# A hybrid decoder layer on eight cores: x transposed on TensorE, split casts, a reordered fill, the sample work in one step, and a tail in column halves

**Profiler page.** How to read it: one execution, slowest core, us unless ns; L and a number is a source line. 1 busy time by engine, 2 the same in 40 slices (tenths; PEclk the granted TensorE clock), 3 DMA queues, 4 the chain that set the end, 5 groups by cost and what they waited for, 6 DMA issues and landing times.

```text
span 511.3 us, 8025 instructions; the slowest of 8 cores (505.1 to 511.3 us)
## 1 busy us (share of the span) xinstructions
PE 426.2 (83%) x2521; PEld 206.5 (40%) x2521; DVE 287.1 (56%) x584; ACT 237.4 (46%) x310; POOL 262.5 (51%) x337
## 2 busy tenths in 40 slices
PE   0657978998899799887688979999999999999545
PEld 0223434443444444444343434444444545444211
DVE  0454777668464748444357474647474757575241
ACT  0253847674453636472431532736355554545220
POOL 1435434952467464667637475465564736353300
PEclk9977989999999999999798989999999999999777
DMA  7999799955744035358326932130403020101001
GB/s 194 321 323 297 244 266 313 318 192 181 234 159 145 0 96 192 127 167 259 110 82 167 291 100 103 42 116 31 144 2 134 2 82 1 42 1 42 21 41 42
DMA packets 49757, 71.90 MB, mean 141 GB/s; under 512 B 3172, under 2 KB 32652, under 8 KB 49716
## 3 DMA queue, kind: packets, MB, share of 16 engines
q1 hardware_dynamic: 49716, 71.39, 44.4%
HBM read 57.75 MB, written 13.63 MB: 140 GB/s over the span
## 4 chain that ended last, share of the span: by engine, by line
PE 56%; DMA 13%; issue 9%; ACT 8%; DVE 6%; POOL 5%; SPq 1%; POOLq 0%; DVEq 0%; ACTq 0%
PE ps_z L627 25%; PE ps_g L900 12%; PE ps_g L864 9%; DMA s_stage<-w_in 8%; PE ps_g L913 2%; ACT s_qk L748 2%; DMA s_stage<-w_out 2%; DMA s_stage<-st 2%; ACT s_tmp L680 1%; PE ps_t L887 1%; ACT s_win L485 1%; DMA s_pst<-pT 1%; POOL s_tmp L732 1%; ACT L680 1%; PE ps_g L975 1%
## 5 line engine op out<-in xcount | busy, mean ns | idle before, releaser
L627 PE MATMUL ps_z<-s_win,s_xt 128*128 128x512 bf16 x952 | 237.2, 396 | 26.2 <-POOL s_xt L582 12.2
L627 PEld LDWEIGHTS ps_z<-s_win,s_xt 128*128 128x128 bf16 x952 | 91.5, 101 | 132.4 <-issue 47.0
L900 PE MATMUL ps_g<-s_wgate,s_xt 128*128 128x512 bf16 x272 | 66.0, 399 | 2.3 <-ACT s_xt L890 1.3
L864 PE MATMUL ps_g<-s_wout,s_xt 128*128 128x512 bf16 x272 | 62.2, 382 | 1.5 <-DVE s_ba L874 1.0
L874 DVE SCALAR_TENSOR_TENSOR s_ba<-ps_g,s_stat,s_gpost 128x1024 f32<-128x1024 f32 x17 | 21.8, 1284 | 61.7 <-POOL s_stat L871 61.6
L917 DVE SCALAR_TENSOR_TENSOR s_ba<-s_ba,ps_g 128x1024 f32<-128x1024 f32 x17 | 20.8, 1221 | 44.0 <-ACT s_ba L904 41.6
L904 ACT ACTIVATE s_ba<-ps_g 128x1024 f32<-128x1024 f32 x17 | 17.4, 1024 | 59.8 <-PE ps_g L900 56.9
L900 PEld LDWEIGHTS ps_g<-s_wgate,s_xt 128*128 128x128 bf16 x272 | 27.3, 102 | 37.0 <-issue 9.5
L652 POOL TENSOR_TENSOR s_kr<-s_tmp 128x512 bf16<-128x512 f32 x16 | 27.1, 1695 | 27.7 <-DVE s_tmp L644 27.7
L864 PEld LDWEIGHTS ps_g<-s_wout,s_xt 128*128 128x128 bf16 x272 | 26.5, 99 | 33.9 <-issue 3.8
L684 POOL TENSOR_SCALAR s_stat<-s_stat 128x1 f32<-128x1 f32 x17 | 7.3, 430 | 56.3 <-DVE s_stat L683 56.2
(11 more groups left out here) (114 smaller groups left out, 714.3 us busy)
## 6 DMA issues: line engine op xcount, KB each, us to landing
s_stage<-w_in SPq DMA_DIRECT2D x22, 512.0 KB, 9.2
s_x<-x SPq DMA_DIRECT2D x17, 512.0 KB, 3.7
yp<-s_x SPq DMA_DIRECT2D x16, 512.0 KB, 2.7
s_xst<-xT SPq DMA_DIRECT2D x13, 512.0 KB
s_stage<-st SPq DMA_DIRECT2D x20, 256.0 KB, 5.0
s_stage<-w_out SPq DMA_DIRECT2D x7, 512.0 KB, 7.2
s_xst<-w_in SPq DMA_DIRECT2D x6, 512.0 KB
s_stage<-w_gate SPq DMA_DIRECT2D x6, 512.0 KB, 8.6
```

The lines of the kernel that those rows point to most:

```text
L627: m = e.matmul(out=zb, lhsT=c.A[:, k, :], rhs=win[:, k, nb * 512:(nb + 1) * 512], start=(k == 0), stop=(k == 7))
L864: m = e.matmul(out=gbank(g0 + n), lhsT=c.A[:, k, :], rhs=wout[:, k, n * 512:(n + 1) * 512], start=(k == 0), stop=(k == 7))
L900: m = e.matmul(out=gbank(g0 + n), lhsT=c.A[:, k, :], rhs=wgate[:, k, n * 512:(n + 1) * 512], start=(k == 0), stop=(k == 7))
```

**Old kernel.**

- time, median of 3: 516.82 us
- profiled execution: time, span of its slowest core: 512.86 us, 511.3 us
- spans of the 8 cores: 505.1 to 511.3 us
- busy: PE, DVE, ACT, POOL: 83%, 56%, 46%, 51%
- PE busy and granted clock, first 20 us: 6.31 us, 1.00
- PE busy and granted clock, 100 to 120 us: 17.90 us, 1.00
- PE busy and granted clock, 350 to 400 us: 47.98 us, 1.00
- fp32 128x128 matmuls of s_out (L961), mean of 8: 357 ns

**Task.**

```python
z = rms_norm(x, g_pre) @ w_in            # 7 blocks of 512: su sv sg rq rk rv rg
a = silu(sg) * (gelu(su) * (W_s @ layer_norm(gelu(sv)) + b_s))   # W_s lower triangular 128x128 per group
q, k = rotary(rq), rotary(rk) * DK ** -0.5
# retention, chunk by chunk, 4 heads, S is 128x128 per head
o = (q k^T * decay) v + w_q * (q S);   S = gamma ** c * S + (w_kv * k)^T v
b = silu(rg) * group_norm(o)
x = x + rms_norm([a, b] @ w_out, g_post)
y = x + sigmoid(x @ w_gate) * (p @ w_ple)
# outputs: y of prompt and sample, the new S of both, the normalised sv rows of the sample
```

**Change tried.** Five parts. (1) For the first four tiles xT is no longer loaded: x is loaded once, ahead of or between the first weights, transposed in fp32 on TensorE (xtr) and cast to bf16 as it leaves PSUM, half on VectorE and half on ScalarE. (2) The two halves of a w_in chunk are cast on VectorE and ScalarE, where one engine had both. (3) In the fill block 6 (rg) is loaded and multiplied ahead of block 2 (sg), and scores are made earlier. (4) All 16 s_inter of the sample tile stand in its own step, spread over it, and q is transposed apart from k so that they can begin early; s_upd writes bank 4 where it wrote bank 3, and stands in three places of each step behind. (5) Behind the last step the gate and ple of the last but one tile stand ahead of the last mixtr, and the last tile has its own function, tail, which makes out, norm, transposes, gate, tanh and store in halves of 512 columns. In every step zsg stands ahead of scores and zrg ahead of uo.

```diff
         def w_chunk(nb, c):
             src = w_in.rearrange("(k p) n -> p k n", p=128)[:, 2 * c:2 * c + 2, nb * 512:(nb + 1) * 512]
             i = stage_load(src, (2, 512))
-            eng = "dve" if wn[0] % 2 == 0 else "act"
-            wn[0] += 1
+            both = []
             for kk in range(2):
+                eng = ("dve", "act")[kk]
                 k = 2 * c + kk
...
-                stg_last[i] = j
+                both.append(j)
+            stg_last[i] = both
...
+        def xtr(pos):
+            c = T(pos)
+            g0 = 2 * (pos % 2)
+            gx = GG[:, g0 * 512:(g0 + 2) * 512].rearrange("p (k n) -> p k n", k=8)
+            BG = [PB("G%d" % (g0 + n), (pos, "xt")) for n in range(2)]
+            for n in range(2):
+                def f(e, n=n):
+                    for k in range(4 * n, 4 * n + 4):
+                        m = e.transpose(out=gx[:, k, :], in_=c.X[:, k * 128:(k + 1) * 128], identity=cfs("ident"))
+                    return m
+                A("pe", f, reads=[Bs(c, "X"), B("cfi")], writes=[BG[n]], cost=4 * 0.11)
+            A("dve", lambda e: e.tensor_copy(out=c.A[:, 0:4, :], in_=gx[:, 0:4, :]), reads=[BG[0]], writes=[Bs(c, "A")], cost=0.67)
+            A("act", lambda e: e.activation(out=c.A[:, 4:8, :], in_=gx[:, 4:8, :], func=AF.Copy), reads=[BG[1]], writes=[Bs(c, "A")],
+              cost=0.6, join=True)
...
+        def qtr(pos):
+            c = T(pos)
+
+            def f(e):
+                for h in range(4):
+                    m = e.transpose(out=PTv[:, h, :], in_=c.QR[:, h * 128:(h + 1) * 128], identity=identb[:])
+                return m
+            A("pe", f, reads=[Bs(c, "QR"), B("identb")], writes=[PB("PT", (pos, "q"))], cost=4 * mm(128))
+            A("act", lambda e: e.activation(out=c.QK[:, 0:4, :], in_=PTv[:, 0:4, :], func=AF.Copy),
+              reads=[PB("PT", (pos, "q"))], writes=[Bs(c, "QT")], cost=c_act(512))
...
+        def tail(pos):
+            c = T(pos)
+            ms2a = stat[c.s][:, 61:62]
+            ssqb = stat[c.s][:, 62:63]
+            bt, BT = ba((pos, "d"))
+            th, BTH = ba((pos, "th"))
+
+            def users(b):
+                return b[0].w + b[0].r
+            ub_, ut_, ux_ = users(BT), users(BTH), users(Bs(c, "X"))
+            hbt = [B("tbt0"), B("tbt1")]
+            hth = [B("tth0"), B("tth1")]
+            hx = [B("tx0"), B("tx1")]
+            for n in range(2):
+                zb, BZ = zbank(n)
+                tg = (BZ[0], (pos, "out"))
+
+                def f(e, n=n, zb=zb):
+                    for k in range(8):
+                        m = e.matmul(out=zb, lhsT=c.A[:, k, :], rhs=wout[:, k, n * 512:(n + 1) * 512], start=(k == 0), stop=(k == 7))
+                    return m
+                A("pe", f, reads=[B("A_%d" % c.s, ("mix", pos))] + [B("wout%d" % k) for k in range(8)], writes=[tg], cost=8 * mm(512))
+                sq = c.ssq2 if n == 0 else ssqb
+                A("act", lambda e, n=n, zb=zb, sq=sq: e.activation(out=c.QK[:, 4 * n:4 * n + 4, :].rearrange("p k n -> p (k n)"), in_=zb,
+                                                                   func=AF.Square, accum_out=sq),
+                  reads=[tg], writes=[B("QT_%d" % c.s if n == 0 else "KT_%d" % c.s, ("dump", pos)), B("sq%d" % n)], cost=0.8)
+                if n == 0:
+                    A("pool", lambda e: e.tensor_scalar(out=ms2a, in0=c.ssq2, scalar1=1.0 / D, scalar2=RMS_EPS, op0=ALU.mult, op1=ALU.add),
+                      reads=[B("sq0")], writes=[B("ms2a")], cost=0.25)
+            A("pool", lambda e: e.tensor_scalar(out=c.ms2, in0=ssqb, scalar1=1.0 / D, scalar2=ms2a, op0=ALU.mult, op1=ALU.add),
+              reads=[B("sq1"), B("ms2a")], writes=[Bs(c, "ms2")], cost=0.25)
+            A("pool", lambda e: e.tensor_tensor(out=c.rstd2, in0=c.ms2, in1=mhalf[:, 0:1], op=ALU.pow),
+              reads=[Bs(c, "ms2"), B("mhalf")], writes=[Bs(c, "rstd2")], cost=0.6)
+            for n in range(2):
+                def f(e, n=n):
+                    for k in range(2):
+                        m = e.matmul(out=gbank(n), lhsT=c.PT[:, k, :], rhs=wple[:, k, n * 512:(n + 1) * 512], start=(k == 0), stop=(k == 1))
+                    return m
+                A("pe", f, reads=[Bs(c, "PT"), B("wple0"), B("wple1")], writes=[PB("G%d" % n, (pos, "ple"))], cost=2 * mm(512))
+            for n in range(2):
+                zb, BZ = zbank(n)
+                tg = (BZ[0], (pos, "out"))
+                sl = slice(n * 512, (n + 1) * 512)
+                qh = "QT_%d" % c.s if n == 0 else "KT_%d" % c.s
+                A("dve", lambda e, zb=zb, sl=sl: e.scalar_tensor_tensor(out=bt[:, sl], in0=zb, scalar=c.rstd2, in1=gpost[:, sl], op0=ALU.mult, op1=ALU.mult),
+                  reads=[tg, Bs(c, "rstd2"), B("gpost")], writes=[hbt[n]], cost=0.72, after=ub_)
+                A("dve", lambda e, sl=sl: e.tensor_tensor(out=c.X[:, sl], in0=c.X[:, sl], in1=bt[:, sl], op=ALU.add),
+                  reads=[Bs(c, "X"), hbt[n]], writes=[hx[n]], cost=0.65, after=ux_)
+                A("dve", lambda e, sl=sl, n=n: e.tensor_copy(out=c.QK[:, 4 * n:4 * n + 4, :].rearrange("p k n -> p (k n)"), in_=c.X[:, sl]),
+                  reads=[hx[n]], writes=[B(qh, ("x1", pos))], cost=0.38)
+            for n in range(2):
+                qh = "QT_%d" % c.s if n == 0 else "KT_%d" % c.s
+
+                def f(e, n=n):
+                    for k in range(4 * n, 4 * n + 4):
+                        m = e.transpose(out=PTv[:, k, :], in_=c.QK[:, k, :], identity=identb[:])
+                    return m
+                A("pe", f, reads=[B(qh, ("x1", pos)), B("identb")], writes=[PB("PT", (pos, "x1", n))], cost=4 * mm(128))
+                A("act", lambda e, n=n: e.activation(out=c.A[:, 4 * n:4 * n + 4, :], in_=PTv[:, 4 * n:4 * n + 4, :], func=AF.Copy),
+                  reads=[PB("PT", (pos, "x1", n))], writes=[B("A_%d" % c.s if n == 0 else "A2_%d" % c.s, ("x1", pos))], cost=c_act(512))
+                for m in range(2):
+                    def f(e, n=n, m=m):
+                        for k in range(4 * n, 4 * n + 4):
+                            r = e.matmul(out=gbank(2 + m), lhsT=c.A[:, k, :], rhs=wgate[:, k, m * 512:(m + 1) * 512], start=(k == 0), stop=(k == 7))
+                        return r
+                    A("pe", f, reads=[B("A_%d" % c.s if n == 0 else "A2_%d" % c.s, ("x1", pos))] + [B("wgate%d" % k) for k in range(8)],
+                      writes=[PB("G%d" % (2 + m), (pos, "gate"))], cost=4 * mm(512))
+            dst = yp[c.t * 128:(c.t + 1) * 128, :]
+            for m in range(2):
+                sl = slice(m * 512, (m + 1) * 512)
+                A("act", lambda e, m=m, sl=sl: e.activation(out=th[:, sl], in_=gbank(2 + m), func=AF.Tanh, scale=0.5),
+                  reads=[PB("G%d" % (2 + m), (pos, "gate"))], writes=[hth[m]], cost=0.62, after=ut_)
+                A("dve", lambda e, m=m, sl=sl: e.scalar_tensor_tensor(out=th[:, sl], in0=th[:, sl], scalar=1.0, in1=gbank(m), op0=ALU.add, op1=ALU.mult),
+                  reads=[hth[m], PB("G%d" % m, (pos, "ple"))], writes=[hth[m]], cost=0.72)
+                A("dve", lambda e, m=m, sl=sl: e.tensor_tensor(out=c.X[:, sl], in0=c.X[:, sl], in1=th[:, sl], op=ALU.add),
+                  reads=[hth[m], hx[m]], writes=[hx[m]], cost=0.65)
+                A("sp", lambda e, m=m, sl=sl: e.dma_start(out=dst[:, sl], in_=c.X[:, sl]), reads=[hx[m]],
+                  writes=[B("yt%d" % m)], slot="oyt%d" % m, nbytes=1 << 18, store=True)
...
-            u = gbank(3)
+            u = gbank(4)
...
         P.pin = True
+        A("sp", lambda e: e.dma_start(out=cf[:, 0:128], in_=cf_d[:, 0:128]), writes=[B("cfi")], slot="c_cfi", nbytes=65536)
+        load_x(0)
         A("sp", lambda e: e.dma_start(out=gT[:], in_=gT_d), writes=[B("gT")], slot="c_gT", nbytes=4096)
-        w_chunk(3, 0)
-        load_xT(0)
-        for cc in (1, 2, 3):
+        A("dve", lambda e: e.tensor_copy(out=identb[:], in_=cfs("ident")), reads=[B("cfi")], writes=[B("identb")], cost=0.2)
+        for cc in range(4):
             w_chunk(3, cc)
+        load_x(1)
         load_rope(0)
+        load_x(2)
+        load_rope(1)
+        load_x(3)
+        load_rope(2)
+        load_rope(3)
+        A("sp", lambda e: e.dma_start(out=cf[:, 128:CF_W], in_=cf_d[:, 128:CF_W]), writes=[B("cf")], slot="c_cf", nbytes=128 * (CF_W - 128) * 4)
+        for p in range(4):
+            gn_eps(p)
+        xtr(0)
         zq(0, 2)
-        for p in (1, 2, 3):
-            load_xT(p)
-            load_rope(p)
-            zq(p)
-        A("sp", lambda e: e.dma_start(out=cf[:], in_=cf_d), writes=[B("cf")], slot="c_cf", nbytes=128 * CF_W * 4)
-        A("dve", lambda e: e.tensor_copy(out=identb[:], in_=cfs("ident")), reads=[B("cf")], writes=[B("identb")], cost=0.2)
+        xtr(1)
+        xtr(2)
+        zq(1)
+        xtr(3)
+        zq(2)
+        zq(3)
         for cc in range(4):
             w_chunk(4, cc)
         for p in range(4):
             zk(p)
```

(164 more changed lines are left out.)

13 lines of the change are left out of this document (9 added, 4 removed).

**Forecast.** The prediction took TensorE to bound the steady steps and the DMA engines to limit the fill. Its terms summed as 4 + 5 + 8.5 = 17.5 us, or 499 us; it predicted 499.5 us, with a range of 491 to 508 us.

**After the run.** The kernel now needs 6.0% less time.

The changed kernel takes 486.05 us (median of 4) where the kernel before takes 516.78: a ratio of 0.9395, with a 95% interval of 0.9353 to 0.9437, or about 31 us less. The prediction was 17.3 us less, with 491 us as its lowest.

What follows compares the result with a forecast made beforehand.

Steps and rivals of the forecast that it cites:

- The sample tile: Around the sample tile's step: spreading the work over one step gets back about half of 12 us, 5 us after denser loads.
- The order of the blocks: Steady steps: bound by TensorE, so no gain counted; at worst the new order costs half a microsecond in each of 12.
- the three holes: Places where TensorE has holes and the change can pay: the fill, the sample tile's step, and the end.
- The end: Behind the last step: about 4.5 us from moving tile 15's gate plus 4 us from halves, 8.5 us in the sum.
- the gate that moves into a wait: At the end: tile 15's gate, 4.67 us, leaves the chain, an exposed 1 us copy replaces it; about 4.5 us net.
- the column halves: Last tile: norm, addition and cast give back 1.5 us, the last gate and other work overlap partly; 4 us in all.
- The fill: Start of the kernel, limited by DMA: 4 us for the whole fill, split casts and rg block included.
- the 2.1 MB of transposed loads: In the fill: dropping four transposed loads takes away 2.1 MB, or 6.5 us at the DMA rate.
- the 357 ns: In the fill: time of one fp32 matmul, pricing 32 transposes at 11 us of TensorE, mostly where it waits for weights.
- strongest way to the other side: Transposes and copies hold up the q block, state loads stall TensorE (2 us lost each), block order costs 6: 518 us.

**Why the prediction was too small.**

The direction was right, and the size was not: 17.3 us less were forecast, 30.7 came. The largest part of the measured gain, and the one that the prediction had most wrong, is the sample tile: all the state work of its attention (16 small products with a loaded state each, s_inter, and the output behind them, s_out) now stands in the tile's own step; before, half of it spilled into the next. With the sample part changed alone the kernel took 505.9 us, 0.9747 of the time before (0.9688 to 0.9805), 13 us less. With the 16 state updates alone spread over more steps, which is one element of that part, it took 0.997 (0.9927 to 1.0014).

A "step" below is the time from one tile's output norm to the next one's, a mean over the eight cores of a profiled execution. Term by term:

- **The sample tile, forecast 5 us, measured 13.** This is the step of the prediction that failed most. It looked at 220 to 260 us, counted 12 us of idle time and low clock, and expected half of it back. Both the stretch and the share were too small. The disturbance ran over three steps, as the stretches of before (core 7) from 216 to 262 and from 262 to 322 us show (length; busy us and instructions of PE, of its weight loads, of DVE, ACT and POOL; granted clock, DMA share, GB/s):

```profile
216.00:262.00 46.00, 35.16 (x234) 17.85 (x235) 18.60 (x35) 20.79 (x29) 26.42 (x37) 0.89 0.55 161
262.00:322.00 60.00, 53.35 (x320) 25.21 (x318) 36.30 (x71) 21.02 (x27) 37.83 (x42) 0.91 0.55 162
```

  TensorE is idle for 10.8 and 6.7 us there, and the clock of 0.89 and 0.91 costs, as an estimate, about 4 and 5 more (11% of 35.2, 9% of 53.4): 26 us, not 12. After, on the same core, the three steps read:

```profile
212.00:247.00 35.00, 28.92 (x193) 15.54 (x194) 15.69 (x29) 14.50 (x20) 22.04 (x29) 0.95 0.51 147
247.00:297.00 50.00, 48.90 (x317) 24.55 (x316) 33.97 (x69) 25.54 (x33) 34.93 (x43) 1.00 0.47 140
```

  6.1 and 1.1 us idle, and under 2 us of clock. Core 7 is the one with the most low clock; over all eight cores TensorE is idle in these three steps for 18.2 us before, 15.1 with the updates alone spread, 8.0 with the whole sample part changed in the kernel before, and 6.8 after. The prediction called the hole a wait for state loads and then for s_out's norm chain. The waits of TensorE before (core 7, total, times, longest) name other things first: from 216 to 262 us the copy of the transposed q and k, behind which the first s_inter stands, costs 2.7 us, the casts of loaded states 3.0 in all, and the copy behind s_out's norm chain 2.7; from 262 to 322 us, 4.5 of the 6.7 us are waits for PSUM bank 3, which the updates share with uo's state product and which VectorE has yet to read (L947 is s_inter, L743 the next tile's transposes of q and k, L801 uo, L975 the updates).

```profile
PE ps_g L947 <- ACT s_qk L748: 2.7, 1, 2.7
PE ps_t L743 <- ACT s_xt L854: 2.7, 1, 2.7
PE ps_g L801 <- DVE s_su L981: 2.7, 2, 1.7
PE ps_g L975 <- DVE s_Sst L817: 1.8, 1, 1.8
```

  The three steps fell by 17.5 us (103.8 to 86.3) with the sample part changed alone; what the spread updates add to the next three steps, 5.1 us with the old order of blocks, is to be taken off. How much of the 13 us is the placing of s_inter and s_out, and how much the transposing of q apart, was not tried.

- **The order of the blocks, forecast nothing, measured some 2 to 6 us.** The prediction said that TensorE bounds the steady steps, so only the three holes could pay. That step failed too. TensorE was 96% busy there, but the missing 0.95 us was one wait, in every step: scores stood right behind ScalarE's copy of the transposed q and k. Putting the old order back into the changed kernel cost 3.6 us by the ratios (0.9465 and 0.9395, whose intervals overlap a little) and 6.2 by its steps. It takes both exchanges: with zsg alone ahead of scores, uo waited 0.98 us for the masked scores, and the time did not fall. Both exchanges in the kernel before cut the steady steps from 23.9 to 23.0 us but lengthened the two steps of packed updates by 3, and gave 2 us in all (0.4 to 3.7), 1.1 by the steps. In the same way packed updates cost the changed kernel 4 to 6 us (8.4 by its steps), while spreading them in the kernel before gave at most 4 (3.5 by its steps). So by the steps the two parts are worth more together than apart; the times alone, with intervals as wide as these differences, do not show it.

- **The end, forecast 8.5 us, measured 8.4** (5.0 to 11.7) with the end alone changed. The two terms of the forecast, 4.5 us for the gate that moves into a wait and 4 for the column halves, were not measured apart.

- **The fill, forecast 4 us.** No run changed it alone. In the profiled executions of the six kernels with the old fill the norm of position 4 starts at 165.4 to 170.2 us, 167.4 on average, and in the four with the new fill at 159.9 to 161.7, 160.9 on average: 6.5 us. The prediction had 6.5 us for the 2.1 MB of transposed loads that go, less 2.5 for the rest; that its first number comes out is in part luck. The last weights of the fill (w_ple) are cast 4.5 us earlier on average (119.5 and 115.1 us), so not all of the 6.5 can be the loads, and the rest may come from what the prediction did not price: the order of the blocks and casts, or GpSimd's cast of the transposed x, for which TensorE waited 12.2 us before (core 7, 10.7 of them ahead of its first matmul). Only part of that wait came back: TensorE now waits 7.2 us for x (core 6), and the first w_in matmul starts no earlier, at 10.6 us on average over the cores where it was 9.8. The transposes were priced too high, at 11 us of TensorE: the 357 ns are durations that overlap, and the 32 transposes keep it busy for 6.2 to 6.8 us by core. Eight stand in front of the first weights, the other 24 (from 16.9 to 24.1 us, core 6) among the q blocks, ahead of a wait of 4.7 us for the next block's weights, so they held up nothing. The profiled execution of before was the quickest of the six in the fill (its time was 512.9 us where the median is 516.8), so the two profiles compared alone show only 3.7 us. Which part of the fill (the single load, the split casts, block 6 first) gives how much was not tried.

The sum, 13 + 4 + 8.4 measured by runs and 6.5 for the fill, read from traces, is 32 us beside the 31 measured; with intervals of 3 us and more on each term, that it fits so well is partly luck. The prediction's strongest way to the other side, 518 us, failed in each of its three points: the transposes held up nothing, the denser state loads left one hole but a smaller one (a wait of 3.8 us), and the new order made the steps shorter.

**What to carry to other kernels.**

In an engine that executes in order, a busy share of 96% in a repeated step can still hide one wait of fixed size: read the list of waits of one steady step before calling it bound, and multiply what it shows by the number of steps, as the most that can come back (here 0.95 us in each of some 9 steps; 2 to 4 us came). Where filler work is moved in front of a waiting instruction, look at the next dependent instruction too, since the wait moves there if nothing stands between. Work that is extra in one step (here a tile's state loads and updates) is measured from the last undisturbed step before it to the first behind it, not by the slice in which its hole is deepest.

**What the runs showed of the hardware.**

- In the clock records of the ten profiled executions the granted clock takes two values only, full and half. From 350 to 440 us it was 1.00 on all eight cores at once, before and after, with 8 matmuls of 512 columns in 1.73 us, and it fell around waits of TensorE: on core 6 after from 223.4 us on, within a wait of 3.8 us that ended at 224.0, which makes the 0.66 of the stretch from 220 to 240 us. The busy share of a stretch does not tell the clock: before (core 7), 15.84 busy of 20 us had 1.00 and the next 20 us, with 15.89, had 0.74. The Trainium skill (TensorE: Matmul & The Clock Gate, What's actually happening) describes the same two levels, 1.2 and 2.4 GHz, as the state of an array that has been idle or busy, and the trace agrees on the levels: matmuls of 512 columns start 427 ns apart at the one and 216 ns at the other. So a wait can cost more than its length: the low stretches around the sample tile cost, as an estimate, about 9 us beside 17.5 of idle time on core 7 before.
- The first 20 us of a run are not at full clock, though the table of the profile before shows 1.00 for them. On the 16 cores of before and after the first clock record comes at 15.9 to 23.4 us and says full; back-to-back matmuls of 512 columns start 427 ns apart until then and 216 from then on. A stretch ahead of the first record shows 1.00 only because nothing is recorded.
- The fp32 128x128 transposes of the fill start 213 ns apart at the half clock and 109 ns apart at the full one (core 6 after), with durations of 420 and 272 ns. Each one's duration is two to two and a half times its distance to the next, so a number of them times the duration overstates what they cost TensorE.
- The same fill, unchanged, reached the norm of position 4 anywhere from 165.4 to 170.2 us in six executions, one each of six kernels. A single profile of before is good to no better than that in a stretch where the DMA engines are busy for 80% to 100% of the time.
